# Modulation of layer one in the front: part of its row blocks on TensorE, weight transfers issued first, rotation angles in four pieces

### What is the reference?

```python
def first_block(x, c, positions, w_ada, b_ada, w_in, ...):          # x 1x256x1024, f32
    cos, sin = rope_tables(positions)
    c_act = jax.nn.silu(c)
    for l in range(DEPTH):                                          # 2 layers
        mod = (c_act @ w_ada[l] + b_ada[l])[:, None, :]             # 1024 x 6144
        sh_m, sc_m, g_m, sh_f, sc_f, g_f = jnp.split(mod, 6, axis=-1)
        h = x * (1.0 + sc_m) + sh_m
        mix = token_mixers(h, w_in[l], w_out[l], ..., cos, sin)
        x = layer_norm(DEEPNORM_ALPHA * x + (1.0 + g_m) * mix, ...)
        h = x * (1.0 + sc_f) + sh_f
        y = moe_ffn(h.reshape(bsz * seq, d), ...)
        x = layer_norm(DEEPNORM_ALPHA * x + (1.0 + g_f) * y.reshape(bsz, seq, d), ...)
    return x
...
def reference(...):
    x = first_block(...)
    return second_block(x, ...)      # two more layers, attention and a feed-forward net
```

### Which lines change?

`EARLY_K` gives TensorE the first row block of `ada0`, `ada1` and `ada2` and the first two of `ada3`, as products of the weights in the slot with `cact`, accumulated in PSUM with the sum over partitions; VectorE starts at row block `first`. SyncE issues only `c` and the shared constants ahead of `ada0`; the positions and the eleven small loads for the parameter columns are issued from ScalarE's queue. The parameter columns are made between `ada1` and `ada2`. The angles are computed in four pieces in a corner of `ones` rather than in `tmp`: one piece between `ada0` and `ada1`, three behind `hT`; the tables are finished ahead of the first rotation. A slot that held one of these four chunks is free when TensorE's sum is done.

```diff
@@ -73,6 +73,7 @@
 EARLY = ((0, 1, 2, 3), ())
+EARLY_K = (1, 1, 1, 2)
 MIXING = ((4, 5, 6, 7, 8, 9), (4, 5))
@@ -313,6 +314,7 @@
         gains_loaded, rows_loaded = sem("gains_loaded"), sem("rows_loaded")
+        positions_loaded = sem("positions_loaded")
         const_loaded, stored, waited = sem("const_loaded"), sem("stored"), sem("waited")
@@ -655,6 +657,31 @@
+            def early_product(c):
+                ps = take(("sum", f"ada{c}"), V, c)
+                pe.wait_ge(G.sem(stage, f"ada{c}"), G.level(stage, f"ada{c}"))
+                w = gslot(stage, f"ada{c}")
+                for j in range(N // P):
+                    for k in range(EARLY_K[c]):
+                        nc.tensor.matmul(ps[:, j:j + 1], w[:, k, j * P:(j + 1) * P], cact[:, k:k + 1], start=(j, k) == (0, 0), stop=False)
+            def early_sum(c):
+                ps = bank(T, ("sum", f"ada{c}"))
+                pe.wait_ge(vector_done, V.at(T, ("acc", f"ada{c}")))
+                for j in range(N // P):
+                    last = nc.tensor.matmul(ps[:, j:j + 1], acc[:, c % 2, j * P:(j + 1) * P], ones[:, 0:1], start=False, stop=j == N // P - 1)
+                last.then_inc(tensor_done, T.step(("sum", f"ada{c}")))
+            def columns():
+                pe.wait_ge(columns_loaded, 16 * COLUMNS)
+                ps = take("columns", V, 7)
+                for n in range(2):
+                    last = nc.tensor.transpose(ps[:, n * P:(n + 1) * P], prm[:, n, :], ident)
+                last.then_inc(tensor_done, T.step("columns"))
             def expert_sum(e):
@@ -673,14 +700,21 @@
             if l == 0:
-                mix_sum(0)
-                mix_sum(1)
+                pe.wait_ge(vector_done, V.of("start", "cact"))
+                early_product(0)
+                columns()
+                early_sum(0)
+                early_product(1)
+                early_sum(1)
                 pe.wait_ge(x_loaded, 16)
+                pe.sem_inc(waited)
             transposed("xT", x, 0, 4, ("xn", "in", 0) if l else None)
             if l == 0:
+                early_product(2)
+                early_sum(2)
                 transposed("xT", x, 1, 6)
-                mix_sum(2)
-                mix_sum(3)
+                early_product(3)
+                early_sum(3)
@@ -1193,13 +1227,9 @@
             T.begin("start")
-            pe.wait_ge(start_loaded, 16 * 3)
+            pe.wait_ge(start_loaded, 16 * 2)
             nc.tensor.transpose(psum[:, 0, 0:KT], c8, ident[0:KT, 0:KT]).then_inc(tensor_done, T.step("c"))
-            pe.wait_ge(columns_loaded, 16 * COLUMNS)
-            for n in range(2):
-                last = nc.tensor.transpose(psum[:, 1, n * P:(n + 1) * P], prm[:, n, :], ident)
-            last.then_inc(tensor_done, T.step("columns"))
-            on_bank[0], on_bank[1] = (V, "start", "cact"), (V, "start", "columns")
+            on_bank[0] = (V, "start", "cact")
             for l in range(DEPTH):
@@ -1226,15 +1256,15 @@
-        def ada(stage, name, s, before):
+        def ada(stage, name, s, before, first=0):
...
             w, a = gslot(stage, name), acc[:, s, :]
-            ts(a, w[:, 0, 0:N], cact[:, 0:1], None, ALU.mult).then_inc(vector_done, V.step())
-            dve.wait_ge(vector_done, V.now())
-            for k in range(1, KT):
+            ts(a, w[:, first, 0:N], cact[:, first:first + 1], None, ALU.mult).then_inc(vector_done, V.step())
+            dve.wait_ge(vector_done, V.now())
+            for k in range(first + 1, KT):
                 stt(a, w[:, k, 0:N], cact[:, k:k + 1], a, ALU.mult, ALU.add).then_inc(vector_done, V.step(("acc", name) if k == KT - 1 else None))
@@ -1413,6 +1443,57 @@
+        def parameter_columns():
+            dve.wait_ge(tensor_done, T.at(V, "columns"))
+            nc.vector.tensor_copy(pcol[:, :], bank(V, "columns")[:, 0:2 * P]).then_inc(vector_done, V.step(("read", "columns")))
+            dve.wait_ge(vector_done, V.now())
+            bcol = pcol[:, B_ADA:B_ADA + 48 * DEPTH].rearrange("p (l c) -> p l c", l=DEPTH)
+            for c in (8, 32):
+                ts(bcol[:, :, c:c + 8], bcol[:, :, c:c + 8], 1.0, None, ALU.add).then_inc(vector_done, V.step())
+            dve.wait_ge(vector_done, V.now())
+        def rotation(t, cos):
+            if (t, cos) == (0, 0):
+                dve.wait_ge(positions_loaded, 16)
+                nc.vector.tensor_copy(posf, posi[:, :]).then_inc(vector_done, V.step())
+                dve.wait_ge(vector_done, V.now())
+            invf = cshared[:, CONST["invf"]:CONST["invf"] + HALF]
+            c1 = 6.28125
+            c2 = float(np.float32(np.float16(TWO_PI - c1)))
+            c3 = TWO_PI - c1 - c2
+            ang, k, r = ones[:, P:P + HALF], ones[:, P + HALF:P + 2 * HALF], ones[:, P + 2 * HALF:P + 3 * HALF]
+            if cos == 0:
+                ts(ang, invf, posf[:, t:t + 1], None, ALU.mult).then_inc(vector_done, V.step())
+                dve.wait_ge(vector_done, V.now())
+            ts(k, ang, 1.0 / TWO_PI, 0.25 * cos, ALU.mult, ALU.add).then_inc(vector_done, V.step())
+            dve.wait_ge(vector_done, V.now())
+            ts(k, k, ROUND, None, ALU.add).then_inc(vector_done, V.step())
+            dve.wait_ge(vector_done, V.now())
+            ts(k, k, -ROUND, None, ALU.add).then_inc(vector_done, V.step())
+            dve.wait_ge(vector_done, V.now())
+            stt(r, k, -c1, ang, ALU.mult, ALU.add).then_inc(vector_done, V.step())
+            dve.wait_ge(vector_done, V.now())
+            for c in (c2, c3):
+                stt(r, k, -c, r, ALU.mult, ALU.add).then_inc(vector_done, V.step())
+                dve.wait_ge(vector_done, V.now())
+            ts(r, r, np.pi / 2 * cos, None, ALU.add).then_inc(vector_done, V.step())
+            dve.wait_ge(vector_done, V.now())
+            o = (cosf if cos else sinf)[:, t, HALF:HD]
+            ts(o, r, -3.141592, 3.141592, ALU.max, ALU.min).then_inc(vector_done, V.step(("angle", t, cos)))
+            dve.wait_ge(vector_done, V.now())
+            if (t, cos) == (TT - 1, 1):
+                nc.vector.memset(ones[:, P:SEQ], 1.0).then_inc(vector_done, V.step("ones"))
+                dve.wait_ge(vector_done, V.now())
+        def rotation_tables(t):
+            dve.wait_ge(scalar_done, A.at(V, ("trig", t)))
+            nc.vector.tensor_copy(cosf[:, t, 0:HALF], cosf[:, t, HALF:HD]).then_inc(vector_done, V.step())
+            ts(sinf[:, t, 0:HALF], sinf[:, t, HALF:HD], -1.0, None, ALU.mult).then_inc(vector_done, V.step())
+            dve.wait_ge(vector_done, V.now())
         def dve_first(l):
@@ -1422,7 +1503,7 @@
                     i = in_turn.index(c)
-                    ada(stage, f"ada{c}", i % 2, f"ada{in_turn[i - 2]}" if i >= 2 else None)
+                    ada(stage, f"ada{c}", i % 2, f"ada{in_turn[i - 2]}" if i >= 2 else None, EARLY_K[c] if c in EARLY[l] else 0)
@@ -1430,7 +1511,9 @@
                 ada_of(0)
+                rotation(0, 0)
                 ada_of(1)
+                parameter_columns()
                 ada_of(2)
@@ -1439,6 +1522,9 @@
                     modulated("xT", "hT", t, mod[1], mod[0])
+                rotation(0, 1)
+                for cos in (0, 1):
+                    rotation(1, cos)
             else:
@@ -1575,6 +1661,8 @@
             for t in range(TT):
+                if l == 0:
+                    rotation_tables(t)
                 rope_chunk("idx", t, NI + 1)
@@ -2145,50 +2233,9 @@
             dve.wait_ge(vector_done, V.now())
-            dve.wait_ge(start_loaded, 16 * 3)
             dve.wait_ge(scalar_done, A.at(V, "sigc"))
...
             dve.wait_ge(vector_done, V.now())
-            dve.wait_ge(tensor_done, T.at(V, "columns"))
-            nc.vector.tensor_copy(pcol[:, :], psum[:, 1, 0:2 * P]).then_inc(vector_done, V.step("columns"))
-            dve.wait_ge(vector_done, V.now())
-            bcol = pcol[:, B_ADA:B_ADA + 48 * DEPTH].rearrange("p (l c) -> p l c", l=DEPTH)
-            for c in (8, 32):
-                ts(bcol[:, :, c:c + 8], bcol[:, :, c:c + 8], 1.0, None, ALU.add).then_inc(vector_done, V.step())
-            dve.wait_ge(vector_done, V.now())
-            nc.vector.tensor_copy(posf, posi[:, :]).then_inc(vector_done, V.step())
-            dve.wait_ge(vector_done, V.now())
-            invf = cshared[:, CONST["invf"]:CONST["invf"] + HALF]
-            c1 = 6.28125
-            c2 = float(np.float32(np.float16(TWO_PI - c1)))
-            c3 = TWO_PI - c1 - c2
-            for t in range(TT):
-                ang, k, r = tmp[:, 0, 0:HALF], tmp[:, 0, HALF:HD], tmp[:, 1, 0:HALF]
-                ts(ang, invf, posf[:, t:t + 1], None, ALU.mult).then_inc(vector_done, V.step())
-                dve.wait_ge(vector_done, V.now())
-                for cos in (0, 1):
-                    ts(k, ang, 1.0 / TWO_PI, 0.25 * cos, ALU.mult, ALU.add).then_inc(vector_done, V.step())
-                    dve.wait_ge(vector_done, V.now())
```

(67 more changed lines are left out.)

### Where does the old version spend its time?

How to read it: one execution, slowest core, us unless ns; L and a number is a source line. 1 busy time by engine, 2 the same in 40 slices (tenths; PEclk the granted TensorE clock), 3 DMA queues, 4 the chain that set the end, 5 groups by cost and what they waited for, 6 DMA issues and landing times.

```text
span 1746.2 us, 19014 instructions
## 1 busy us (share of the span) xinstructions
PE 1636.7 (94%) x7427; PEld 1242.3 (71%) x7427; DVE 1085.4 (62%) x1649; ACT 723.8 (41%) x1093; POOL 0.2 (0%) x4
## 2 busy tenths in 40 slices
PE   2998999999998999999999889899999898999998
PEld 2565568888884655688888677778887687788885
DVE  7478588686655765884544646864546557645455
ACT  0123344343421333434343346753345566634345
POOL 0000000000000000000000000000000000000000
PEclk9999999999999999999999989899999998999999
DMA  8746555877764623556464642146465451435641
GB/s 315 261 151 241 193 181 193 299 279 257 249 224 157 227 89 118 181 194 239 151 212 165 229 121 97 49 145 210 154 226 182 143 180 49 145 121 168 208 167 47
DMA packets 218458, 314.98 MB, mean 180 GB/s; under 512 B 22388, under 2 KB 147708, under 8 KB 218240
## 3 DMA queue, kind: packets, MB, share of 16 engines
q1 hardware_dynamic: 218368, 313.76, 52.1%
HBM read 312.70 MB, written 1.05 MB: 180 GB/s over the span
## 4 chain that ended last, share of the span: by engine, by line
PE 83%; DVE 12%; ACT 3%; issue 1%; SPq 0%; DMA 0%; DVEq 0%; ACTq 0%
PE psum L548 19%; PE psum L549 18%; PE psum L550 18%; PE psum L514 9%; PE psum L923 3%; DVE tmp L1217 2%; PE psum L555 2%; DVE arena L1217 2%; DVE gring_parts L1214 2%; PE psum L601 1%; PE psum L1101 1%; PE psum L534 1%; PE psum L535 1%; PE psum L536 1%; PE psum L490 1%
## 5 line engine op out<-in xcount | busy, mean ns | idle before, releaser
L550 PE MATMUL psum<-arena_parts,hT_parts 128*128 128x512 f32 x968 | 383.4, 396 | 0.0
L1214 DVE TENSOR_TENSOR gring_parts<-gring,arena_parts 128x2048 fp32r<-128x2048 f32 x121 | 272.0, 2288 | 50.8 <-ACT arena_parts L2204 50.4
L2204 ACT ACTIVATE arena_parts<-gring 128x2048 fp32r<-128x2048 f32 x121 | 225.5, 1917 | 0.5
L1214 DVE TENSOR_TENSOR arena_parts<-psum,ex_parts 128x256 fp32r<-128x256 f32 x106 | 44.6, 420 | 288.1 <-ACT ex_parts L2204 287.9
L549 PE MATMUL psum<-gring_parts,arena_parts 128*128 128x512 f32 x544 | 217.7, 400 | 0.0
L550 PEld LDWEIGHTS psum<-arena_parts,hT_parts 128*128 128x128 f32 x968 | 183.4, 189 | 43.1
L514 PE MATMUL psum<-gring,hT 128*128 128x512 f32 (+1 forms) x448 | 199.7, 599 | 12.4 <-DVE arena L1214 4.7
L2204 ACT ACTIVATE ex_parts<-psum 128x256 fp32r<-128x256 f32 x106 | 40.4, 381 | 401.3 <-PE psum L601 401.3
L548 PE MATMUL psum<-arena_parts,o_cat_parts 128*128 128x512 f32 x512 | 203.8, 398 | 0.0
L549 PE MATMUL psum<-gring_parts,o_cat_parts 128*128 128x512 f32 x512 | 202.3, 395 | 0.0
L548 PE MATMUL psum<-arena_parts 128*128 128x512 f32 x464 | 185.8, 400 | 11.6 <-DVE gring_parts L1214 5.8
(11 more groups left out here) (232 smaller groups left out, 2241.8 us busy)
## 6 DMA issues: line engine op xcount, KB each, us to landing
gring<-in_w_ada SPq DMA_DIRECT2D x24, 2048.0 KB, 9.8
gring<-in_w_ffn_in SPq DMA_DIRECT2D x44, 1024.0 KB, 8.6
gring<-in_w_in SPq DMA_DIRECT2D x16, 2048.0 KB, 12.0
gring<-in_w_gate SPq DMA_DIRECT2D x32, 1024.0 KB, 7.3
gring<-in_w_up SPq DMA_DIRECT2D x32, 1024.0 KB, 9.8
dring<-in_w_down SPq DMA_DIRECT2D x32, 1024.0 KB, 5.0
dring<-in_w_ffn_out SPq DMA_DIRECT2D x22, 1024.0 KB, 5.0
gring<-in_w_out SPq DMA_DIRECT2D x8, 2048.0 KB, 7.8
```

Source lines behind the costliest of these rows:

```text
L550: return nc.tensor.matmul(ps, lo, w, start=False, stop=stop)
L1214: return nc.vector.tensor_tensor(o, a, b, op)
L2204: return nc.scalar.activation(o, a, ACT.Copy)
```

### How fast was the old version?

| | |
|---|---|
| median of 3 runs | 1745.46 us (1745.02 to 1747.98) |
| profiled execution, own time | 1747.96 us |
| profiled execution, span | 1746.2 us |
| granted TensorE clock, mean | 0.978 of full speed |
| busy: TensorE matmul / VectorE / ScalarE | 1636.7 / 1085.4 / 723.8 us |
| chain that ended last | PE 83%, DVE 12%, ACT 3%, issue 1% |
| read from memory | 312.70 MB, 180 GB/s over the span |

### What happened to the run time?

New time over old: 0.9957, so close to no change.

The changed kernel takes 1739.89 us in the median (1737.97 to 1741.07), the kernel before, run beside it, 1747.9 us (1745.02 to 1750.12): a ratio of 0.9957, 95% interval 0.9944 to 0.997, which is 5.2 to 9.8 us less. The spans of the two profiled executions are 1736.2 and 1746.2 us.

What follows compares the result with a forecast made beforehand. VectorE's chain was taken to set hT's start: 8.5 us from the earlier first chunk plus 3.9 for five steps less, minus 3 for columns and an angle piece and 0.5 for transfers, gave 8.9 us: 1736.5 us, range 1733 to 1741.

Steps and rivals of the forecast that it cites:

- What bounds the front: Ahead of the first projection: nothing can be projected before hT, and VectorE's chain sets its start, at 45.41 us.
- Start of the chain: VectorE's first chunk: issued at 1.60 instead of 6.90 us, begun at about 10.2 instead of 18.69 us, 8.5 us gained.
- Row blocks taken off VectorE: VectorE's work on the four chunks: five steps less, of 0.78 us each, take away 3.9 us.
- Columns and one angle piece: VectorE between the chunks: about 3 us of the preparation it did from 8.90 to 18.69 us come back.
- the other angle pieces and the sines: Behind hT: three angle pieces and the sines fall into VectorE's idle time while TensorE does the first projection.
- Transfers nearly bind: Front: 9.4 MB of chunks and x are in at about 28.5 us, just when VectorE reaches the fourth; 0.5 us off.
- The whole shift reaches the end: Behind hT: TensorE is busy 77.7 of 79.6 us, so the whole shift, 8.9 us, should reach the end.
- The late small loads: Strongest counter-case, ScalarE's queue: loads land late, delays eat up the gain, 1745 to 1747 us; chance within 0.2% 0.07.

### Why was the prediction right, and where a step of it missed?

**Main cause.** The kernel is 8.0 us faster in the median (1739.89 against 1747.9 us, ratio 0.9957, interval 0.9944 to 0.997) because VectorE starts to make hT, the input of the first projection, 7.5 us earlier (37.90 against 45.41 us), and TensorE is busy 78.5 of the 80 us behind it. At 520 us the same instruction still stands 6.9 us earlier; the last 1 us of the 8.0 us is not assigned to anything. The earlier issue of the first weight chunk, together with the place of the parameter columns (the small vectors that VectorE used to copy ahead of all chunks) behind the second chunk, carries it: with the small loads alone put back ahead of the first chunk, hT went back by 5.0 us (to 42.92 us) and the kernel to 1746.72 us, 0.9994 of before (0.9985 to 1.0004). TensorE's share of the row blocks gives 2.0 us: with all of them on VectorE hT was at 39.94 us, the kernel at 1742.14 us.

**What bounds the front.** The prediction named VectorE's chain, which first made columns, angles and tables, of which the sums over the chunks need none. Right for the kernel before: it began on the first chunk at 18.69 us. After the change three things bind in turn: the landing of the first chunk (VectorE begins at 9.94 us, forecast 10.2), VectorE's steps, and at the end TensorE.

**Start of the chain.** The prediction gave 8.5 us for an earlier start on the first chunk; 8.75 us were measured (18.69 to 9.94 us). But the two halves of the change need each other, which the sum did not separate: with the transfers' order alone changed, the kernel got slower, 1752.56 us, 1.0042 of before (1.0026 to 1.0059), since VectorE's preparation stood behind the small loads and these came later; with VectorE's order alone changed, hT gained only 0.7 us and the kernel took 1748.52 us, 1.0011 of before (1.0002 to 1.002). That it is the place of the columns rather than of the angles is worked out from two kernels: with the transfers' order alone changed, columns and angles both stood first and hT was at 50.18 us; with everything changed but all four angle pieces first, it was at 37.76 us. No kernel moved the columns alone.

**Row blocks taken off VectorE.** The prediction gave 3.9 us for five steps less. This step failed by half: it was worth 2.0 us in hT. The 3.9 us came off VectorE's list (its last step ended at 33.47 us, 9.7 us earlier than before), but the prediction let TensorE do its products for nothing. TensorE works through its own list: sum of the third chunk, transposes of x, then 3.41 us of products for two row blocks of the fourth, and only then the last sum, 1.95 us after VectorE was done. So hT came at 37.9, not near 36 us, and the forecast of 1736.5 us was too low. With one row block instead of two on TensorE the sum started at once and hT came at 36.73 us, 1.17 us earlier, with one step more on VectorE.

**Columns and one angle piece.** The prediction gave 3.0 us back for them; 2.98 us were measured. That the other angle pieces and the sines fall into idle time held: the last sine ended at 46.24 us and the first tables at 46.5 us, just ahead of VectorE's first read of the `idx` result at 46.74 us. With all angles ahead of the first chunk again hT was at 37.76 us, so their place no longer matters for hT: most of the work falls into VectorE's wait for the first chunk.

**Transfers nearly bind.** The prediction took 0.5 us off for this. It was close, but there was no loss: in the chain that ended last the third chunk's transfer ends at 23.30 us, and VectorE came from the columns at 23.38 us. Less work on VectorE ahead of the third chunk could therefore have gained no more than 0.1 us.

**The whole shift reaches the end.** The prediction carried 8.9 us to the end. The shift at the `idx` transposes was 7.18 us and it stayed at 6.9 to 7.2 us as far as 520 us, so what arose in the front was carried on, but it was 1.7 us less than forecast. The step from 7.84 us (start of the first projection) to 7.18 us is TensorE's pace, below. The total, 1736.5 us, was forecast from a median of 1745.46 us. The measured 1739.89 us lie 3.4 us above it: 2.4 us because the kernel before ran at 1747.9 us beside the changed one, 0.9 us because the difference is 8.0 and not 8.9 us. That the total came this close is in part luck: the row blocks gave 1.9 us too little, the 0.5 us for the transfers were not lost, and 1 us of the measured 8.0 us lies outside the shift that the traces show for the change.

**The late small loads.** The strongest way to the other side, by the prediction, was that the small loads land late behind the big ones and hold up all the rest. They did come late, at 13.02 instead of 8.10 us, but cost nothing, as VectorE asks for the columns only at 22.67 us. With the transfers alone changed, where VectorE makes the columns first, the same lateness cost 4.8 us in hT. The Trainium skill, DMA: Bandwidth & Descriptors, section "Issuing engines are not separate DMA queues", says that transfers of different issuing engines run on the same 16 DMA engines and interleave. The trace agrees: the last small load was issued at 8.07 us from ScalarE's queue and waited for until 13.02 us, 4.9 us later, while the transfers ran at 364 to 395 GB/s; before, while they still ran at 25 to 49 GB/s, it took from 6.54 to 8.10 us.

### What carries over to other kernels?

Early transfers are a gain only if the engine that consumes them does not first wait, in its own list, for something that the new order makes later: move both, and put what is needed last behind the first work. Moving work from the busy engine to an idle one frees it only as far as the idle engine's list has room ahead of the joint step; read when that engine comes to the last sum, and give it no more than fits before. Compare two traces by the shift of one and the same instruction along the run: here 7 us until 520 us tells the change from the clock's dips, which moved the end by 3 us.

### What did the runs show of the hardware?

TensorE starts the first projection at half pace, and for how long differs by kernel. Weight loads (PEld) of the first projection; before, then changed:

```profile
50.11 0.34 PEld L514 LDWEIGHTS psum<-gring,hT 128*128 128x128 f32 x1 [0.22 <-issue]
50.67 7.64 PEld L514 LDWEIGHTS psum<-gring,hT 128*128 128x128 f32 x27 [0.22 <-issue]
```

```profile
43.93 0.34 PEld L516 LDWEIGHTS psum<-gring,hT 128*128 128x128 f32 x1 [0.22 <-issue]
44.48 6.64 PEld L516 LDWEIGHTS psum<-gring,hT 128*128 128x128 f32 x24 [0.22 <-issue]
```

At first the loads stand 0.55 us apart, later 0.28 us (27 in 7.64 us, 24 in 6.64 us). The slow pace lasts from 47.21 to about 50.7 us before, from 39.37 to about 44.5 us in the changed kernel: 1.6 us longer at half pace, 0.8 us lost, close to the step from 7.84 to 7.18 us. In the kernel with the order of the transfers alone changed it lasted over 5 us again, from 51.99 to 57.66 us. TensorE had sat idle for 2.1 us just before in each of the three.

In that third trace the granted clock shows what the slow pace is. Its timeline, and then windows of it (window, span, busy time of TensorE, its weight loads, VectorE, ScalarE and GpSimd with the number of instructions, granted clock, share and rate of transfers):

```profile
37.35 3.60 PE L490 MATMUL psum<-cshared,x 128*128 128x128 f32 x16
...
41.59 1.05 PE L655 MATMUL psum<-ones,tmp 128*128 128x1 f32 x8 [0.65 <-DVE tmp L1217]
...
48.02 1.86 PE L655 MATMUL psum<-ones,tmp 128*128 128x1 f32 x8 [5.37 <-DVE tmp L1217]
```

```profile
41.00:43.00 2.00, 1.05 (x8) 0.97 (x8) 1.86 (x5) 0.00 (x0) 0.00 (x0) 1.00 1.14 451
48.00:50.00 2.00, 1.86 (x8) 1.78 (x8) 0.17 (x2) 0.00 (x0) 0.00 (x0) 0.50 1.04 402
52.00:57.60 5.60, 5.60 (x10) 3.49 (x11) 0.82 (x3) 1.13 (x4) 0.00 (x0) 0.50 1.05 394
```

The granted clock is 0.50 of full speed, 1.2 GHz, over the slow part of the projection. Right behind 3.6 us of transposes a sum over partitions took 1.05 us at a clock of 1.00 (2.4 GHz); after 5.4 us of idling the same sum took 1.86 us at 0.50. The slow windows of the kernel before and of the changed kernel read 1.00, but that is no measurement: these two traces hold no clock entry ahead of 51.04 and 44.54 us, which is where their slow pace ends. The Trainium skill, TensorE: Matmul & The Clock Gate, section "What's actually happening", says that the array runs at 1.2 GHz when idle and at 2.4 GHz once it is busy. The paces of 0.55 and 0.28 us and the clock of 0.50 agree with it. All sums in the front of the changed kernel took 1.85 to 1.87 us, as at 0.50; so TensorE very likely did its part of the front at 1.2 GHz, which no clock entry shows directly.

The granted clock near the same work differs between executions: 0.77 against 0.95 in 8 us around 530 us, beside a step of 1.5 us in how much earlier the changed kernel is, a fifth of what the front gained.
